# A top-4-of-32 expert layer: the experts worked on in an order computed on the chip from their token counts

**Profiler page.** How to read it: one execution, slowest core, us unless ns; L and a number is a source line. 1 busy time by engine, 2 the same in 40 slices (tenths; PEclk the granted TensorE clock), 3 DMA queues, 4 the chain that set the end, 5 groups by cost and what they waited for, 6 DMA issues and landing times.

```text
span 1694.9 us, 53436 instructions
## 1 busy us (share of the span) xinstructions
PE 1455.9 (86%) x22286; PEld 910.5 (54%) x22287; DVE 624.6 (37%) x1858; ACT 250.8 (15%) x679; POOL 323.7 (19%) x510
## 2 busy tenths in 40 slices
PE   2998996778876899999999998999969977896996
PEld 1554444555544566666666665666536534563664
DVE  1264698655637233233223322323212211221332
ACT  1222223333320010110011100001000000010100
POOL 2000000000002223223222322232212211221232
PEclk9999997888985899999999999999979977998998
DMA  9464103000045996697999699994999999999796
GB/s 331 162 256 149 50 1 149 1 16 13 1 162 223 392 411 241 233 413 288 409 411 408 263 359 411 412 377 157 411 418 366 411 416 416 414 371 416 277 412 233
DMA packets 88410, 477.13 MB, mean 282 GB/s; under 512 B 10516, under 2 KB 21752, under 8 KB 39160
## 3 DMA queue, kind: packets, MB, share of 16 engines
q1 hardware_dynamic: 72808, 454.92, 65.4%
q0 software_dynamic: 15568, 21.79, 6.4%
HBM read 462.11 MB, written 16.65 MB: 282 GB/s over the span
## 4 chain that ended last, share of the span: by engine, by line
PE 51%; DVE 14%; DMA 14%; SPq 12%; ACT 4%; issue 4%; DVEq 0%; POOL 0%; ACTq 0%; POOLq 0%
PE psum L969 13%; SPq L305 12%; PE psum L948 12%; DMA W<-w_down 10%; PE psum L714 7%; PE psum L933 6%; PE psum L765 4%; DMA W<-w_up 2%; DMA W<-w_ada 2%; PE psum L955 1%; DVE SMALL L1368 1%; DVE SMALL L1363 1%; ACT SMALL L640 1%; PE psum L830 1%; DVE SMALL L1366 1%
## 5 line engine op out<-in xcount | busy, mean ns | idle before, releaser
L933 PE MATMUL psum<-W,SMALL 128*32 128x128 f32 x9984 | 348.6, 284 | 30.2 <-DMA W<-w_up 30.2
L969 PE MATMUL psum<-W,SMALL 128*32 128x256 f32 x4992 | 318.2, 394 | 32.7 <-DMA W<-w_down 27.2
L933 PEld LDWEIGHTS psum<-W,SMALL 128*32 128x32 f32 x9984 | 282.8, 111 | 73.7 <-DMA W<-w_up 39.4
L948 PE MATMUL psum<-W,SMALL 128*32 128x256 f32 x4992 | 293.5, 386 | 33.6 <-issue 19.4
L948 PEld LDWEIGHTS psum<-W,SMALL 128*32 128x32 f32 x4992 | 162.0, 112 | 157.4 <-issue 41.4
L969 PEld LDWEIGHTS psum<-W,SMALL 128*32 128x32 f32 x4992 | 147.2, 112 | 150.7 <-DMA W<-w_down 38.4
L1363 DVE TENSOR_TENSOR SMALL<-psum,biasT 128x256 f32<-128x256 f32 x78 | 33.1, 425 | 494.8 <-PE psum L955 494.8
L714 PE MATMUL psum<-W 128*128 128x512 f32 (+1 forms) x384 | 157.1, 564 | 0.9 <-ACT W L502 0.9
L465 POOL DMA_INDIRECT acc_scratch<-SMALL,gidx x78 | 123.8, 1587 | 73.3 <-POOL SMALL L462 65.3
L636 ACT ACTIVATE SMALL<-psum 128x256 f32<-128x256 f32 x78 | 30.0, 384 | 697.3 <-PE psum L948 697.3
L450 POOL COPY SMALL<-SMALL 128x256 f32<-128x256 f32 x78 | 31.2, 400 | 485.9 <-PE psum L909 479.8
(11 more groups left out here) (255 smaller groups left out, 1296.3 us busy)
## 6 DMA issues: line engine op xcount, KB each, us to landing
W<-w_up SPq DMA_DIRECT2D x128, 1024.0 KB, 27.2
W<-w_down SPq DMA_DIRECT2D x128, 1024.0 KB, 27.2
W<-w_gate SPq DMA_DIRECT2D x128, 1024.0 KB, 19.9
W<-w_ada SPq DMA_DIRECT2D x6, 4096.0 KB, 16.7
W<-w_in SPq DMA_DIRECT2D x5, 2048.0 KB, 7.8
W<-w_out SPq DMA_DIRECT2D x1, 4096.0 KB, 17.7
W<-x SPq DMA_DIRECT2D x4, 512.0 KB, 9.3
W<-x SPq DMA_DIRECT2D x1, 2048.0 KB, 7.9
```

The costliest lines, as they stand in the source:

```text
L933: ins = pe.matmul(bank[2 + hf][BS * q:BS * q + BS, 0:P], xT[:, k % 2, k // 2, :], w, start=(k == 0), stop=(k == KT - 1))
L948: ins = pe.matmul(bank[0][BS * q:BS * q + BS, 0:DQ], xT[:, k % 2, k // 2, :], GATE[s][:, k, DQ * q:DQ * q + DQ], start=(k == 0), stop=(k = ...
L969: ins = pe.matmul(bank[6][BS * q:BS * q + BS, 0:DQ], aT[:, 4 * hf + i, :], DOWN[s][:, k, DQ * q:DQ * q + DQ], start=(k == 0), stop=(k == K ...
```

**Starting point.**

| what | value |
|---|---|
| time, median of 3 runs | 1699.27 us (1690.62 to 1700.25) |
| profiled execution: its own time, its span | 1696.73 us, 1694.9 us |
| PE busy over the span | 1455.9 us (86%) |
| DVE busy | 624.6 us (37%) |
| read from HBM / mean rate over the span | 462.11 MB / 282 GB/s |
| blocks of 32 rows (executions of the loop's body) | 78 |
| first and last gate product (L948) start at | 550.7 us, 1670.1 us |
| issue of the store of the output (L363) | 1685.74 us |
| loads of w_gate, w_up, w_down | 128 each, of 1024 KB |

**Task.**

```python
def moe(h, router_w, router_b, w_gate, b_gate, w_up, b_up, w_down, b_down):
    logits = (hf @ router_w + router_b).astype(jnp.float32)
    top_vals, top_idx = lax.top_k(logits, TOP_K)          # TOP_K = 4, N_EXPERTS = 32
    gates = jax.nn.softmax(top_vals, axis=-1)
    ...
    def expert_block(args):
        xb, e = args
        g = xb @ w_gate[e] + b_gate[e]                    # 1024 x 1024 each
        u = xb @ w_up[e] + b_up[e]
        g = jnp.minimum(g, SWIGLU_LIMIT)
        u = jnp.clip(u, -SWIGLU_LIMIT, SWIGLU_LIMIT)
        a = g * jax.nn.sigmoid(SWIGLU_ALPHA * g) * (u + 1.0)
        return a @ w_down[e] + b_down[e]
    ...
    contrib = ybuf[dest].astype(jnp.float32) * g_s[:, None]
    y = jax.ops.segment_sum(contrib, tok_s, num_segments=T)
```

**Modification.** The experts 0 and 1 stay at places 0 and 1. The other 30 are ranked by their number of tokens (number of the expert breaks ties), on the chip: the lightest goes to place 2, the heaviest to place 3, the second lightest to place 4, and so on, so that the two of middle weight come last. The chip computes a key, a rank and a place per expert on VectorE, and three matmuls turn them into rows: the block counts in order of places, the number of the expert at each place (`perm`), and the start of each expert. `cum` now runs over places; SyncE reads the expert for its loads from `perm`, and VectorE the one for the biases. TensorE's loop and GpSimd's are as they were. TensorE issues the new matmuls before those that the routing had behind them.

```diff
@@ constants
+    c[:, C_FIRST] = np.where(np.arange(P) < 2, np.arange(P), 1e4)
@@
-        cum = sb("cum", NE + 1, I32)
+        cum = sb("cum", 2 * NE + 1, I32)
+        perm = cum[:, NE + 1:2 * NE + 1]
@@ SyncE, expert loads
                 for s in range(2):
                     e = pr * 2 + s
+                    x_e = sp.value_load(perm[0:1, bass.ds(e, 1)], min_val=0, max_val=NE - 1)
                     last = sp.snap(blocks_before(e - 1))
                     sp.wait_ge(sem("gate_done"), last)
-                    whole("gate", e, GATE, s)
+                    whole("gate", x_e, GATE, s)
                     sp.wait_ge(sem("up_done1"), last)
-                    whole("up", e, UP, s)
+                    whole("up", x_e, UP, s)
                     sp.wait_ge(sem("down_done"), last)
-                    whole("down", e, DOWN, s)
+                    whole("down", x_e, DOWN, s)
@@ TensorE, routing
             pe.matmul(bank[0][:, 0:128], tri, mask, start=True, stop=True)
-            pe.matmul(bank[0][:, 128:256], ones, mask, start=True, stop=True).then_inc(sem("routing_pe"), 1)
+            pe.matmul(bank[0][:, 128:256], ones, mask, start=True, stop=True)
+            for t in range(NT):
+                ins = pe.matmul(bank[7][0:NE, 0:NE], mask[:, t * NE:(t + 1) * NE], ones[:, 0:NE],
+                                start=(t == 0), stop=(t == NT - 1))
+            ins.then_inc(sem("routing_pe"), 1)
+            pe.wait_ge(sem("routing_dve"), ROUTED["order_mats"])
+            pe.matmul(bank[7][:, 64:160], ones[0:NE, :], ordmat, start=True, stop=True).then_inc(sem("routing_pe"), 1)
+            pe.wait_ge(sem("routing_dve"), ROUTED["starts_mat"])
+            pe.matmul(bank[1][:, 256:288], ones[0:NE, :], starts, start=True, stop=True).then_inc(sem("routing_pe"), 1)
@@ VectorE, routing
             half = 0.5 - 0.5 / BS
-            link(ts(nb, offs[:, NT * NE:(NT + 1) * NE], 1.0 / BS, half, ALU.mult, ALU.add))
-            link(ts(nb, nb, ROUND, -ROUND, ALU.add, ALU.add))
-            link(ts(nb, nb, 1.0, None, ALU.max))
+            count = bank[7][0:NE, 0:1]
+            link(stt(keyrow, offs[0:NE, NT * NE:(NT + 1) * NE], 64.0, iota[0:NE, 0:NE], ALU.mult, ALU.subtract))
+            link(stt(keycol, count, 64.0, ecol, ALU.mult, ALU.subtract))
+            link(ts(above, keyrow, keycol, None, ALU.is_gt))
+            link(dve.tensor_reduce(rankcol, above[:, 2:NE], AX, ALU.add))
+            link(ts(nbcol, count, 1.0 / BS, half, ALU.mult, ALU.add))
+            link(ts(nbcol, nbcol, ROUND, -ROUND, ALU.add, ALU.add))
+            link(ts(nbcol, nbcol, 1.0, None, ALU.max))
+            link(ts(lowcol, rankcol, 2.0, 3.0, ALU.mult, ALU.add))
+            link(ts(poscol, rankcol, -2.0, 60.0, ALU.mult, ALU.add))
+            link(tt(poscol, poscol, lowcol, ALU.min))
+            link(ts(poscol, poscol, 2.0, CT[0:NE, C_FIRST:C_FIRST + 1], ALU.max, ALU.min))
+            link(ts(ordmat[:, 0:NE], iota[0:NE, 0:NE], poscol, nbcol, ALU.is_equal, ALU.mult))
+            link(ts(ordmat[:, NE:2 * NE], iota[0:NE, 0:NE], poscol, ecol, ALU.is_equal, ALU.mult))
+            ts(ordmat[:, 2 * NE:3 * NE], ident[0:NE, 0:NE], poscol, None, ALU.mult).then_inc(sem("routing_dve"), 1)
+            link(tt(rk, bank[0][:, 0:128], offs[:, 0:128], ALU.add))
+            dve.wait_ge(sem("routing_pe"), ROUTED["order_rows"])
+            ts(starts, bank[7][0:NE, 128:160], poscol, nbcol, ALU.is_gt, ALU.mult).then_inc(sem("routing_dve"), 1)
+            link(dve.tensor_copy(nb, bank[7][:, 64:96]))
             link(dve.tensor_tensor_scan(cumf[:, 1:33], one32, nb, 0.0, ALU.mult, ALU.add))
-            dve.tensor_copy(cum[:, :], cumf).then_inc(sem("cum_ready"), 1)
-            link(tt(rk, bank[0][:, 0:128], offs[:, 0:128], ALU.add))
-            link(stt(t3(rk), cumf[:, 0:NE].unsqueeze(1).to_broadcast([P, NT, NE]), float(BS), t3(rk), ALU.mult, ALU.add))
+            link(dve.tensor_copy(perm, bank[7][:, 96:128]))
+            dve.tensor_copy(cum[:, 0:NE + 1], cumf).then_inc(sem("cum_ready"), 1)
+            dve.wait_ge(sem("routing_pe"), ROUTED["starts_done"])
+            link(stt(t3(rk), bank[1][:, 256:288].unsqueeze(1).to_broadcast([P, NT, NE]), float(BS), t3(rk),
+                     ALU.mult, ALU.add))
@@ VectorE, expert loop
             with dve.Fori(0, NE) as e:
+                x_e = dve.value_load(perm[0:1, bass.ds(e, 1)], min_val=0, max_val=NE - 1)
...
-                    gate_act(e, b1, n)
-                    up_act(0, e, b1, n + 2)
-                    up_act(1, e, b1, n + 4)
+                    gate_act(x_e, b1, n)
+                    up_act(0, x_e, b1, n + 2)
+                    up_act(1, x_e, b1, n + 4)
```

More of the change, by code:

```diff
@@ L40 @@
 LIMIT = 7.0
-ROUTED = {"logits_sb": 1, "mask_ready": 2, "gate_sub": 3, "biasT_done": 4, "ge_ready": 5,
-          "logits_T": 1, "brow_T": 2, "rank_done": 3, "gate_T": 4, "tables_done": 5}
+ROUTED = {"logits_sb": 1, "mask_ready": 2, "gate_sub": 3, "biasT_done": 4, "ge_ready": 5, "order_mats": 6,
+          "starts_mat": 7,
+          "logits_T": 1, "brow_T": 2, "rank_done": 3, "order_rows": 4, "starts_done": 5, "gate_T": 6, "tables_done": 7}
 ALPHA = 1.702
@@ L52 @@
 C_COS, C_SIN, C_TOK, C_QUARTER, C_BLOCK = 384, 448, 512, 516, 518
-C_ALL = C_BLOCK + MAXB
+C_FIRST = C_BLOCK + MAXB
+C_ALL = C_FIRST + 1
 C_ID = C_ALL
@@ L194, in build @@
         qbase = X[:, 360:361]
+        keyrow, above, starts = X[0:NE, 364:396], X[0:NE, 396:428], X[0:NE, 428:460]
+        keycol, nbcol, rankcol, poscol, lowcol = [X[0:NE, 460 + i:461 + i] for i in range(5)]
+        ordmat = X[0:NE, 1312:1408]
+        ecol = CT[0:NE, C_TOK:C_TOK + 1]
         OH = X[:, 512:1024]
```

**After the run.** Change in run time: -2.6%.

| | before | after |
|---|---|---|
| time, median | 1699.14 us (4 runs) | 1652.66 us (4 runs, 1651.25 to 1653.62) |
| after / before | | 0.9736, 95% interval 0.9704 to 0.9769 |
| span of the profiled execution | 1694.9 us | 1649.4 us |
| start of the loop's first gate matmul to start of its last gate matmul | 550.7 to 1670.1: 1119.4 us | 554.5 to 1624.5: 1070.0 us |

The kernel is 46 us faster where 71 us were forecast, and its time lies just above the forecast range. A gate product is 64 matmuls and takes 3.6 us. The times 1670.1 and 1624.5 are the starts of its last matmul: the last gate product runs from 1666.9 to 1670.5 us before and from 1621.3 to 1624.9 us after. So the loop up to the end of the last gate product is 1119.8 us before and 1070.4 us after: 49.4 us less, with 3.8 us more ahead of it. The whole difference of the spans (45.5 us) is in these two.

What follows compares the result with a forecast made beforehand. The prediction took the loop as bound by TensorE at experts with many blocks and by DMA at those with few. It summed 1699 - 125 + 51 + 4 = 1629 us and predicted 1628 us, range 1606 to 1652.

Steps and rivals of the forecast that it cites:

- forecast direction and mechanism: Expert loop: alternating light and heavy experts hides loads and cuts stalls from about 125 to 51 us; faster by over 1%: 0.94.
- The routing term: Ahead of the loop: about 16 small VectorE steps and two trips to TensorE add 4 us, in full.
- The stalls that stay: Expert loop in the new order: 51 us of stalls remain, instead of 125 in the old order.
- first two experts: Start of the loop, order fixed: their stall of 10 us stays.
- first heavy expert and the light one ahead: Places 2 and 3: some 8 us of stall come at the first heavy expert.
- heavy behind light: Heavy expert behind a one-block one loads only after the previous heavy one's gates: 3 us, six times, 18.
- the last four pairs: End of the loop, four blocks each: 52 us of TensorE against 60.6 us of loading, about 15 us of stall.
- the price of a load: Every expert's weights: 12.6 MB at 416 GB/s take 30.3 us.
- The lead at the start of the last pairs: Loads run up to two experts ahead, so the last four pairs, bound by DMA, cost only about 15 us.
- The block counts: Light and heavy pairs in the new order: three of six blocks, eight of five, four of four.
- The way in which the time was to come out slower: Next heavy load about 10 us late instead of 3, over 14 pairs, lower clock: about 1725 us; slower: 0.02.

**Why the forecast direction and mechanism were right and the size was not.**

**The cause of the gain.** An expert's weights are 12.6 MB and took about 31 us to load, whatever its number of blocks; TensorE needs 12.9 us a block, one to five blocks per expert. With two sets of buffers, a load can be hidden only behind the one or two experts before it. In the old order, experts of one and two blocks followed each other, and the loop lost 123 us in all (1119.8 us up to the end of the last gate product, against 996.9 us for 77 blocks at 12.9 us and a gate product of 3.6). With light and heavy in turn it lost 74 us. The waits of TensorE (PE) for weights in the loop, first before, then after (total us, times, longest), went from 73.0 to 38.2 us:

```profile
PE psum L933 <- DMA W<-w_up: 30.2, 22, 2.3
PE psum L969 <- DMA W<-w_down: 27.2, 19, 2.1
PE psum L948 <- DMA W<-w_gate: 12.5, 12, 1.4
PE psum L940 <- DMA W<-w_down: 3.1, 3, 1.1
```

```profile
PE psum L988 <- DMA W<-w_down: 24.1, 21, 1.9
PE psum L952 <- DMA W<-w_up: 10.1, 8, 1.9
PE psum L967 <- DMA W<-w_gate: 2.6, 2, 1.3
PE psum L959 <- DMA W<-w_down: 1.4, 2, 1.0
```

The rest of the 49.4 us is busy time, less 3 us of other idle time that came in: the page has TensorE busy for 1455.9 us before and 1438.4 us after, with a few matmuls more, at a mean granted clock of 0.930 and 0.943.

The new routing steps with the old order kept left the loop at 1122.0 us (from the start of the first gate matmul to the start of the last one; 1119.4 before, 1070.0 with the new order) and the time at 1699.63 us, 1.0019 of the kernel before: the order is the whole of the gain. That it acts through load time shows where the load is cut by a quarter (three of four pieces of w_down are not loaded; one execution of each order): then the old and the new order are 27 us apart in the loop instead of 49, and TensorE waits for weights for 26.1 us in the old order and for 7.6 us in the new one; the old order's waits are in runs of one-block experts.

**The routing term was right.** About 4 us was forecast for the new steps ahead of the loop, 3.8 us were seen, in full on the path: VectorE's small steps and two matmuls that TensorE waits for ahead of its bias products.

**The stalls that stay were forecast as 51 us and are 74.** Term by term, at 12.9 us a block, from the distances of the gate loads in the trace of the new kernel; the last column has the same for the new kernel with the gathers and scatters of the loop left out. A place is an expert's position in the order.

| stall | forecast us | measured us | how | without gathers and scatters, us |
|---|---|---|---|---|
| first two experts | 10 | 9 | 605.83 - 554.5 = 51.3, less three blocks and a gate product (42.3) | 5 |
| first heavy expert and the light one ahead | 8 | 16 | 93.4 for six blocks (77.4) | 15 |
| heavy behind light, and all else up to place 23 | 18 | 15 | 1384.75 - 699.27 = 685.5 for 52 blocks (670.8) | 7 |
| the last four pairs | 15 | 34 | 1624.9 - 1384.75 = 240.2 for 16 blocks (206.4) | 12 |

The 15 us up to place 23 are not all waits for weights: TensorE goes from block to block in 12.7 us within an expert and in up to 13.9 us where the expert changes, also where nothing waits for DMA, and the flat 12.9 us doesn't hold that.

**The step that failed is the price of a load, and the lead that was counted on with it.** Of the 23 us by which the stalls exceed the forecast, 19 are in the last four pairs, which were forecast at 15 us and cost 34. The sum took 30.3 us per expert, which is 12.6 MB at the 416 GB/s of a window. But that rate is of all that DMA moves, the gathers of rows and the scatter-adds of results too. Where DMA is the limit, an expert's loads took 31.5 us: the four experts at places 26 to 29, 8 blocks or 103 us of TensorE, took 126.1 us. The old trace had the number: in its starved stretch the gate loads move on by three experts in 1437.78 - 1344.35 = 93.4 us, 31.1 us an expert.

```profile
1344.35 9.82 SPq L305 DMA_DIRECT2D W<-w_gate  x4
...
1376.27 8.79 SPq L305 DMA_DIRECT2D W<-w_gate  x4
...
1406.08 10.24 SPq L305 DMA_DIRECT2D W<-w_gate  x4
...
1437.78 9.14 SPq L305 DMA_DIRECT2D W<-w_gate  x4
```

With gathers and scatters left out of the loop, DMA moved 422 GB/s of weights, 29.8 us an expert, the four-block pairs at places 26 to 29 took 52.6 and 53.7 us (63.6 and 62.5 with them), the last four pairs lost 12 us instead of 34, and the loop was 35 us shorter. DMA hardly pauses from about 950 us on in the new kernel, so 1.2 us more for each of some twenty loads adds up to an estimate of 24 us, close to the 23. What is measured is the step from 31.5 to 29.8 us; no run had a load of 30.3 us. The Trainium skill's page "DMA: Bandwidth & Descriptors" says, under "Queues, rings and completion order", that each DMA engine serves the queues that have work for it in turn, packet by packet. The run without the second queue's traffic fits with that: the weights went from 12.58 MB in 31.5 us, 399 GB/s, to 422 GB/s. The turns themselves no run here shows.

**The lead at the start of the last pairs was taken as full.** The forecast let loads run two experts ahead when the four-block pairs began, so that only about 15 us would be lost. The block counts were misread by a little (three pairs of six, eight of five and four of four, where it was four, six and five), and one four-block pair (one and three) came early. DMA had been busy without a pause since then, with shares of 1.01 to 1.03 in every window from 1175 to 1600 us, and from place 26 on TensorE went at the pace of the loads. Without gathers and scatters DMA still paused right before the last four pairs (a share of 0.86 from 1350 to 1375 us), so there the lead was full, and they lost 12 us. How much the misread counts cost beside the price of the load is open.

**The stall at the first heavy expert cost twice its forecast, yet is worth nothing by itself.** TensorE needs the heavy expert's weights after five blocks, 64 us, when three experts' loads, 95 us, have to be through. The price of a load hardly enters it, as it was still 15 us with gathers and scatters left out. With heavy and light exchanged in each pair that stall was gone (64.6 us for its five blocks) and the time was 1650.42 us against 1652.66, the loop 1071.9 against 1070.0: the time came back as loss where DMA is the limit. So adding the stalls up as separate costs was itself only a way to count them, not what a cure of one would bring.

**The way in which the time was to come out slower did not occur.** It was a wait of 10 us for each heavy expert behind a light one. Behind the first one a pair of one and five blocks took 78.6 us for 77.4 us of work. The danger was real in another order only: with the same pairs mixed, pairs of six and four in turn, a round of ten blocks took 143.2 us instead of 129 and the kernel 1676.35 us, 0.9902 of before. That run also points to the feature of the order that matters: not that the sums are even over some pairs, but that the expert whose loads come last has a long one in front of it. What order is best for these counts was not tried, and of the remaining 74 us only the 35 us that go with the gathers and scatters are taken apart by a run.

**What to carry to other kernels.**

Where the loads are of equal size and the work on them is not, the order decides how much of them is hidden: put long work in front of and behind short work, and look at how far ahead the buffers let loads run, as evening out over a longer stretch than that brings nothing. Take the price of a load from the distance of loads in a stretch where DMA is the limit in the kernel's own trace, not from bytes over the rate of a window, since other queues' bytes are in that rate. A stall early in such a loop is worth curing only if DMA isn't the limit behind it.

**What the runs showed of the hardware.**

Gathers and scatter-adds of 1 KB rows weigh more than their bytes: in the loop they are 20.59 MB of 409 MB (5%) and 9.1% of the DMA engines' time. At two blocks per expert they are 0.53 MB, which at 416 GB/s would be 1.3 us; the load of an expert took 31.5 us with them and, by the rate of 422 GB/s, 29.8 us without, 1.7 us apart. A starved TensorE loses more than its waits: in the window from 625 to 650 us of the new kernel the granted clock was 0.68, a mean of stretches at 2.4 GHz and at 1.2 GHz, behind gaps in its work. Over the whole kernel the new order took 34.8 us of waits for weights away and 17.5 us of busy time for the same products.
